# Gate buffers change roles at the end of the gate stage, and 24 row fetches move into the down stage

**Trace summary.** How to read it: one execution, slowest core, us unless ns; L and a number is a source line. 1 busy time by engine, 2 the same in 40 slices (tenths; PEclk the granted TensorE clock), 3 DMA queues, 4 the chain that set the end, 5 groups by cost and what they waited for, 6 DMA issues and landing times. The chain is left out here.

```text
span 3060.1 us, 42913 instructions
## 1 busy us (share of the span) xinstructions
PE 2819.4 (92%) x15144; PEld 2446.3 (80%) x15144; DVE 2401.9 (78%) x5125; ACT 849.3 (28%) x1272; POOL 1330.3 (43%) x1088
## 2 busy tenths in 40 slices
PE   7999999798999999999989998899969988899897
PEld 5777777586998999999989997888758767677776
DVE  5676556533768989989679996899769888899998
ACT  4223333222322222222222221255322222222223
POOL 0000000001214666566446664077747677765551
PEclk8999999899999999999999999999989999999999
DMA  4111111123338999999779997279999999999995
GB/s 173 43 43 43 57 44 55 64 83 131 126 105 300 346 357 383 366 354 395 286 283 354 362 363 274 73 207 268 318 364 400 400 399 392 381 398 407 407 407 194
DMA packets 359877, 795.99 MB, mean 260 GB/s; under 512 B 34408, under 2 KB 165996, under 8 KB 357536
## 3 DMA queue, kind: packets, MB, share of 16 engines
q0 software_dynamic: 124832, 424.38, 36.4%
q1 hardware_dynamic: 168048, 331.75, 29.8%
q10 hardware_dynamic: 66832, 37.78, 4.3%
HBM read 695.62 MB, written 98.18 MB: 259 GB/s over the span
## 5 line engine op out<-in xcount | busy, mean ns | idle before, releaser
L1286 PE MATMUL u_p<-hn_hi,u_hi 128*128 128x384 f32 (+2 forms) x1856 | 630.6, 340 | 63.1 <-DVE u_lo L1280 41.6
L1287 PE MATMUL u_p<-hn_lo_r,u_hi 128*128 128x384 f32 (+2 forms) x1856 | 623.5, 336 | 0.0
L1288 PE MATMUL u_p<-hn_hi,u_lo 128*128 128x384 f32 (+2 forms) x1856 | 623.4, 336 | 0.0
L1791 POOL DMA_INDIRECT s_ring<-in_peer_u,row_idx x264 | 341.3, 1293 | 277.6 <-DVE s_dots L1922 151.0
L1286 PEld LDWEIGHTS u_p<-hn_hi,u_hi 128*128 128x128 f32 x1856 | 355.5, 192 | 76.1 <-DVE u_lo L1280 47.4
L2249 PE MATMUL y_p<-v_hi,w_hi 128*128 128x512 f32 x1024 | 327.4, 402 | 89.1 <-DVE w_lo L2334 89.1
L2204 POOL DMA_INDIRECT y_ring<-in_peer_v,late_cols x256 | 308.7, 1206 | 169.1 <-DVE y_late L2347 101.4
L2347 DVE SCALAR_TENSOR_TENSOR y_late<-y_ring,late_cols,y_late 128x1024 f32<-128x1024 f32 x256 | 329.1, 1286 | 48.3 <-DMA y_ring<-in_peer_v,late_cols 28.3
L1287 PEld LDWEIGHTS u_p<-hn_lo_r,u_hi 128*128 128x128 f32 x1856 | 355.5, 192 | 2.3
L1288 PEld LDWEIGHTS u_p<-hn_hi,u_lo 128*128 128x128 f32 x1856 | 355.2, 191 | 2.5
L1922 DVE CUSTOM_DVE_ANT_0 s_ring<-s_ring,yt 128x1024 f32<-128x1024 f32 x260 | 318.0, 1223 | 31.8 <-DVE s_dots L1922 2.2
(11 more groups left out here) (409 smaller groups left out, 5194.9 us busy)
## 6 DMA issues: line engine op xcount, KB each, us to landing
u_raw<-in_peer_ut SPq DMA_DIRECT2D x106, 512.0 KB, 6.9
act_scratch<-act_tile SPq DMA_DIRECT2D x128, 256.0 KB
late<-in_peer_v SPq DMA_DIRECT2D x32, 1024.0 KB, 9.3
down_raw<-in_peer_v SPq DMA_DIRECT2D x32, 1024.0 KB
hn_lo<-in_peer_ut SPq DMA_DIRECT2D x48, 512.0 KB
wp_raw<-in_w_heads SPq DMA_DIRECT2D x64, 256.0 KB, 3.4
late<-in_w_query SPq DMA_DIRECT2D x16, 1024.0 KB, 6.1
late_act_scratch<-act_tile SPq DMA_DIRECT2D x128, 128.0 KB, 6.3
```

The source lines that it names most:

```text
L1286: mm(b, uh[:, r % 3, k, :], hn_hi[:, k, t], start=(k == 0), stop=False)
L1287: mm(b, uh[:, r % 3, k, :], hn_lo[:, k, t], start=False, stop=False)
L1288: last = mm(b, ul[:, r % 3, k, :], hn_hi[:, k, t], start=False, stop=(k == ND - 1))
L1791: nc.gpsimd.indirect_dma_start(out=ring[:, s, :], out_offset=None, in_=src, in_offset=bass.IndirectOffsetOnAxis(ap=idx[:, column:column + ...
```

**Starting point.**

- median of 3 runs: 3063.93 us (3054.43 to 3065.33)
- profiled execution: its own time: 3061.89 us
- profiled execution: span, first to last instruction: 3060.1 us
- mean granted PE clock (share of full speed): 0.965
- busy share: PE, DVE, POOL, ACT: 92%, 78%, 43%, 28%
- gate stage's last gate store issued: 2185.7 us
- down stage, first DVE product to last with an add behind it: 2252.2 to 3008.2 us

**Reference program.**

```python
a   = gelu(einsum('thkd,td->thk', u_tab[e_idx], x))           # up: one scalar for each picked expert
out = einsum('thk,thkd->td', gate * a, v_tab[e_idx])          # down: weighted sum of rows of peer_v
y   = rmsnorm(x + out)                                        # output rows
```

**Modification.**

`gbuf[0]` becomes `g_late` and `gbuf[1]` the stage's own buffer, so `late` holds the seventh gate block and the eighth is stored from the other buffer. SP loads the rows and activations of the first two pairs into `late` as soon as the seventh block is stored (`saved[0]`), between `tile_in(152)` and `tile_in(153)`, and the gates of these pairs after the eighth (`saved[1]`). The 24 gathers behind the gates and their DVE adds are gone from the gate stage; `KEPT` grows from 64 to 88, so they are made in the down stage.

```diff
@@ class Pair @@
     def load(self, sp, A, a_dram, g_dram, j):
+        self.load_rows(sp, A, a_dram, j)
+        self.load_gates(sp, g_dram, j)
+    def load_rows(self, sp, A, a_dram, j):
         sp.dma_start(self.v[:, :, :], A["peer_v"][...]).then_inc(self.v_in, 16)
         sp.dma_start(self.a[:, :, :], a_dram[...]).then_inc(self.a_in, 16)
+    def load_gates(self, sp, g_dram, j):
         sp.dma_start(self.g[:, :, :, :], g_dram[j]).then_inc(self.g_in, 16)
@@ gate stage @@
-        gbuf = [sb(st, "gbuf", [P, NK, SUB]), g_late]
+        gbuf = [g_late, sb(st, "gbuf", [P, NK, SUB])]
@@ gate stage, POOL @@
-            pool.wait_ge(saved[0], 16 * NJ + 16)
-            for n in range(TAIL):
-                ...
-                nc.gpsimd.indirect_dma_start(out=tail_ring[:, n % RING, :], ...)
@@ gate stage, SP @@
-            for e in range(R0, R0 + 2):
-                tile_in(sp, e)
+            tile_in(sp, R0)
+            first = [Pair(sem, s, late[:, s * SLOT:(s + 1) * SLOT]) for s in range(2)]
+            sp.wait_ge(saved[0], 16 * NJ + 16)
             for s in range(2):
-                sp.wait_ge(saved[s], 16 * NJ + 16)
+                first[s].load_rows(sp, A, a_dram, s)
+            tile_in(sp, R0 + 1)
+            sp.wait_ge(saved[1], 16 * NJ + 16)
             for s in range(2):
-                Pair(sem, s, late[:, s * SLOT:(s + 1) * SLOT]).load(sp, A, a_dram, g_dram, s)
+                first[s].load_gates(sp, g_dram, s)
@@ gate stage, DVE @@
-            for x, e in enumerate(range(R0 + 1, NJOB)):
+            for e in range(R0 + 1, NJOB):
                 u_low(dve, nc.vector, e, e)
-                for n in range(TAIL * x // (NJOB - R0 - 1), TAIL * (x + 1) // (NJOB - R0 - 1)):
-                    ...
-                    v.scalar_tensor_tensor(y, tail_ring[:, n % RING, :], wt[:, c:c + 1], y, ...)
@@ down_phase @@
-    KEPT = NG - K2_ADDS - TAIL
+    KEPT = NG - K2_ADDS
```

More of the change, by code:

```diff
@@ L53 @@
 PICKS = 144
-TAIL = 24
 FULL, LATER, EARLY = range(3)
@@ L1992, in up_phase @@
         act_in = [sem(f"y_act_in{i}") for i in range(NG2 // SUB)]
-        tail_ring = gbuf[0][:, :, :].rearrange("p a b -> p (a b)").rearrange("p (n d) -> p n d", d=D)
-        tail_in = [sem(f"g_row_in{i}") for i in range(RING)]
-        tail_done = sem("g_add")
         @block.gpsimd
@@ L2202, in row @@
                     pool.wait_ge(add_done, n - RING + 1)
-                at = idx[:, NG - KEPT + n:NG - KEPT + n + 1] if n < KEPT else cols[:, n - KEPT:n - KEPT + 1].bitcast(U32)
+                at = idx[:, K2_ADDS + n:K2_ADDS + n + 1] if n < KEPT else cols[:, n - KEPT:n - KEPT + 1].bitcast(U32)
                 nc.gpsimd.indirect_dma_start(
@@ L2345, in adds @@
                     into = row_of(t)
-                    weight = wt[:, NG - KEPT + k:NG - KEPT + k + 1] if k < KEPT else picked[:, k - KEPT:k - KEPT + 1]
+                    weight = wt[:, K2_ADDS + k:K2_ADDS + k + 1] if k < KEPT else picked[:, k - KEPT:k - KEPT + 1]
                     v.scalar_tensor_tensor(into, ring[:, k % RING, :], weight, into, ALU.mult,
```

**Effect.** About level: a run takes 0.48% more time than it did.

The changed kernel takes 3081.49 us (median of 9 runs, 3069.44 to 3097.16), the kernel before beside it 3064.59 (9 runs). The ratio is 1.0048, 95% interval 1.0029 to 1.0068: 15 us or 0.5% slower. The forecast was 3075, with an own range of 3063 to 3084 and, with the rivals, 3052 to 3092.

The account below looks back on a forecast made before the run. The prediction took POOL to bound the down stage until its last pick, then DVE. Border -27, rows +53 and wait -13 sum to +13 on 3061.89, giving 3075 us; own range 3063 to 3084, with rivals 3052 to 3092.

Parts of the forecast that it names:

- What bounds the stage: Down stage: POOL sets how fast rows come until its last pick, 442.4 us; then DVE, 12.34 us a pair.
- The account with the 0.30 us gaps: POOL from 2252 to 2700 us: busy time plus issue gaps make 430 of 448 us, though busy reads 74 to 79%.
- pairs 1 to 15: Start of the down stage: 5.87 rows a pair, so 14 to 15 us each at POOL's pace, before under 12.
- The border, -27: Between gate and down stage: the first down-stage product comes at 2225 instead of 2252.2 us, bounds -31 and 0.
- The store's time out of two queues' shares: Last gate store at the border: 14.5 us plus 13.6 us for transfers beside it, landing about 28 us after 2185.7.
- PE's six tiles: At the border: six tiles on PE from 2185.24 end at 2219 us, from 11.3 us for tiles 152 and 153.
- PE alone: Border if only PE's tiles set it: first product at 2221 us, the -31 bound.
- The rows, +53: Down stage after the last pick: 168 rows left instead of 144, 24 at 2.21 us each; bounds 31 and 53.
- The wait, -13: POOL's 12.7 us wait in the down stage, where pair loads fall behind, taken as gone; bounds -13 and 0.
- Rival 1: Down stage's first part: POOL's wait stays and DMA sets the pace; +26, 3088 us, chance 0.27.
- Rival 2: Down stage's first part: POOL's pace loosens with less crowding by DVE and DMA; -7, 3055 us, chance 0.17.
- Rival 3: Down stage: the moved rows hide, as PE is busy only 88 to 95%; 3022 us, chance 0.05.

Follow-up runs that it names:

- run 3: Changed kernel, each down-stage pick replaced by POOL memsets that move no data: one per pick 0.9963, three per pick 1.0069 of the kernel before.
- run 4: Kernel before with TAIL = 0: gathers leave the gate stage, buffers keep their roles, first pairs load after the last store; 1.0053 of the kernel before.
- run 7: Kernel before with the loads of y and gf issued after the last pair's reload instead of ahead of pair 12's; 1.0001 of the kernel before.

**Why the prediction was right, step by step.**

*What bounds the stage.* Right in the part that decides, and too wide in its start. That POOL's time holds the rows is shown for pairs 17 to 32 (run 3), and DVE with its pairs sets the pace after the last pick, at the cadence that rows 5 gave. The account with the 0.30 us gaps, which the busy share leaves out, was the reading that carried it. But from "POOL works without a break" the prediction concluded that POOL sets the pace from its first gather on, and in the first 16 pairs it does not, or hardly: without a pick they take 182.3 us in the kernel before, with them 180.5. That pairs 1 to 15 came out at its 14 us each (225.7 us for 16) is luck in this: without any picks they take 13.6.

*The border, -27.* Measured -29.2. The store's time out of two queues' shares, 28 us, was 28.4. That ACT's store would share the DMA engines with SP's loads, as the Trainium skill has it ("DMA: Bandwidth & Descriptors", "Queues, rings and completion order"), the trace agrees with: 28.4 us with 3.15 MB of loads beside it, 19.7 without (run 4). PE's six tiles took as long as counted (33.6 us), with no gap between them; the load of tile 157, behind the four pair loads, came 6.0 us late for ACT but in time for PE, and the two stores of activations behind the gates set the end. The prediction did not say that the early loads are worth nothing here; its own numbers (PE alone gives 2221) pointed to it, and run 4 shows it.

*The rows, +53.* Measured +54.2 from the last pick to the 63rd pair. The last pick follows row 175 in both kernels; so 168 rows are left instead of 144. This is a sum that is cut at the last pick. Cut by pairs, the whole 45 us stand there at the 17th pair (225.7 against 180.5 us), and the pairs behind it take as long in one kernel as in the other (588.5 and 588.2).

*The wait, -13.* The mis-sized term. The wait went as forecast, but POOL's part shrank by 8.7: its 288 instructions add up to 345 us against 342, and the gaps between them are 12.2 us less. In run 7, where the wait goes because 2.6 MB of loads move behind the last reload, POOL's part shrinks by 2 and the time by nothing. As two executions of one stage differ by 7 us (run 4), how much of the 13 the change got stays open.

*The rivals.* Rival 1 (the wait stays): no, no wait over 0.6 us before the last pick. Rival 2 (POOL's pace loosens): the mean of L2204's kept rows fell from 1.325 to 1.269, picks rose from 1.122 to 1.189; no. Rival 3: no. The sum is +13, against +15 by the runs and 16.3 by the profiled executions from the last gate store's issue on (their 19.6 has 3.3 of earlier code in it). That it is so close is partly luck, with terms that the traces give only to some 7 us.

**What to carry to other kernels.**

Add an engine's gaps between back-to-back instructions to its busy time before saying that it has slack: POOL at 79% was full, while DMA engines at a share of 0.97 were not the bound. But an engine without a pause is not yet the bound either: in the first 16 pairs POOL was at work but for one wait, and taking its picks away gained 8 us in one kernel and nothing in the other. A trial that takes its work away, read stretch by stretch, tells. Work moved between stages is not priced by its own engine time: 24 rows at 1.3 us of DVE's time lengthened the stage by 45.5 us, 1.9 us each, where POOL's picks held the rows, and by 30.9, 1.3 us each, where there were no picks. And where one queue issues two kinds of work, the ratio in which they are mixed is a tuning knob of its own: 4/7 instead of 2/3 took the whole loss back.

**What had not been expected of the hardware.**

The time at which the last gate store is issued, after some 2180 us of code that is the same in all these kernels, differs from one profiled execution to the next: 2185.7 before, 2189.0 after, 2176.1 in the changed kernel without picks, 2201.7 in run 7. Differences of a few us are therefore read better from the length of the stage that changed than from one whole time, and that length too has repeated only to 7 us (run 4).

Between two gathers on POOL lies a gap of 0.30 us, between a gather and a memset behind it none, and between a memset and a gather behind it 0.16. So the gap depends on the kinds of both instructions, and one can't be swapped for another at the same cost without looking.
